# Softmax division in halves of two heads, low parts at new key blocks on GpSimd, and heads multiplied by their norm ahead of the split

## The diff under test

Each step's division is done as two halves of two heads, at kt = 7 and kt = 10 of the next step. In steps 2 to 4 GpSimd takes the low parts of nine fixed key blocks (before it took every other block of the running count: 8, 9 and 8). The heads are multiplied by their norm factor in one pass before they are split, so the second half of the output projection leaves PSUM with a single addition on VectorE; the multiplication into a tile of its own and the additions of it on GpSimd are gone. The norm's sums of squares come after the second tile of the pooled half instead of after the third. One weight tile's low part goes from GpSimd to VectorE.

```diff
-    OUT_AT, TAIL_AT, Q2_AT = 7, 8, 15
+    TAIL_AT, Q2_AT = 8, 15
+    OUT_AT = (7, 10)
     POOL_FROM = 8
+    POOL_AT = (0, 2, 5, 7, 8, 10, 11, 13, 15)
-    SUMS_AT = 2
+    SUMS_AT = 1
-    POOL_CUTS = (3, 4, 5)
+    POOL_CUTS = (3, 4)
-    MIX_READY = (1, 2, 5, 6)
         def on_pool(n):
-            return n >= POOL_FROM and n % 2 == 0
+            return n % 2 == 0 and n >= POOL_FROM if n < NKT else n % NKT in POOL_AT
...
# GpSimd
-            for b in range(OUT_PAIRS - 1):
-                pool.wait_ge(t_done, b + 1)
-                pool.wait_ge(base_done, b + 1)
-                pool.tensor_tensor(flat(x2, b), flat(x2, b), t_mix[:, b % 2, :], ALU.add).then_inc(x2_done, 1)
...
+            pool.wait_ge(sq2_done, 2)
+            pool.tensor_tensor(sum_x2[:], sq_x2[:, 0, :], sq_x2[:, 1, :], ALU.add).then_inc(sum2_done, 1)
+            pool.wait_ge(sq2_done, 3)
+            pool.wait_ge(sum2_done, 1)
+            pool.tensor_tensor(sum_x2[:], sum_x2[:], sq_x2[:, 0, :], ALU.add).then_inc(sum2_done, 1)
...
# TensorE, in out_half
-                                pe.wait_ge(mix_lo_done, MIX_READY[k])
+                                pe.wait_ge(mix_lo_done, k + 1)
...
# ScalarE
-            def mix_high(i):
-                k, t = PARTS[i]
-                split_hi(act, mix_hi[:, k, t], m.o_sb[:, k, t], g_mix[:, k:k + 1]).then_inc(mix_hi_done, 1)
+            def mix_high(k):
+                act.wait_ge(o_scaled_done, k // 2 + 1)
+                split_hi(act, mix_hi[:, k, :], o_scaled[:, k, :], g_mix[:, k:k + 1]).then_inc(mix_hi_done, 1)
...
             mixer_norm(ATTENTION)
+            for k in range(GROUPS):
+                mix_high(k)
...
# VectorE
-            def normalise(s):
+            def normalise(s, j):
                 qt, g = s // KV, s % KV
...
+                dve.reciprocal(rden[:, two], oT[HD:P, two]).then_inc(rden_done, 1)
+                dve.wait_ge(rden_done, 2 * s + j + 1)
                 for odd in range(2):
+                    head = slice((2 * j + odd) * P, (2 * j + odd + 1) * P)
+                    last = dve.tensor_tensor(m.o_sb[odd * HD:(odd + 1) * HD, 2 * g + j, qt * P:(qt + 1) * P], oT[0:HD, head],
                                              rden[:, head], ALU.mult)
...
+            def scale_heads(j):
+                by = rs_mix[:, ATTENTION, :].unsqueeze(1).broadcast_to([P, 2, OWN])
+                dve.tensor_tensor(o_scaled[:, pair(j), :], m.o_sb[:, pair(j), :], by, ALU.mult).then_inc(o_scaled_done, 1)
...
-                    if kt == OUT_AT - 1 and s:
-                        normalise(s - 1)
+                    if kt in OUT_AT and s:
+                        normalise(s - 1, OUT_AT.index(kt))
...
             mixer_reciprocal(POOLING)
             base(0)
+            base(1)
             mixer_reciprocal(ATTENTION)
-            for b in range(1, OUT_PAIRS):
-                base(b)
-            for w in range(HI, 2 * HI):
-                split_w(w)
+            scale_heads(0)
+            scale_heads(1)
+            for k in range(GROUPS):
+                mix_low(k)
+            split_w(HI + 1)
+            base(2)
+            base(3)
+            split_w(HI + 2)
+            split_w(HI + 3)
             for b in range(OUT_PAIRS):
                 dve.wait_ge(w_used, OUT_PAIRS + b + 1)
-                if b >= 2:
-                    dve.wait_ge(x2_done, b - 1)
-                scaled_half(t_mix[:, b % 2, :], WIDE + b, ATTENTION).then_inc(t_done, 1)
-                if b == OUT_PAIRS - 1:
-                    dve.wait_ge(t_done, OUT_PAIRS)
-                    dve.wait_ge(base_done, OUT_PAIRS)
-                    dve.tensor_tensor(flat(x2, b), flat(x2, b), t_mix[:, b % 2, :], ALU.add).then_inc(x2_last, 1)
+                dve.wait_ge(base_done, b + 1)
+                dve.tensor_tensor(flat(x2, b), ps[:, WIDE + b, :], flat(x2, b), ALU.add).then_inc(x2_done, 1)
```

More of the change, by code:

```diff
@@ L677, in attend_and_feed @@
     UP_X2 = X2_SUMS - UP
-    SUMS_AT = 2
+    SUMS_AT = 1
     ATTENTION, POOLING = 0, 1
-    POOL_CUTS = (3, 4, 5)
+    POOL_CUTS = (3, 4)
     LAST = GROUPS // 2
-    EARLY = [(0, slice(0, OWN)), (1, slice(0, OWN)), (2, slice(0, P)), (3, slice(0, P))]
-    LATE = [(2, slice(P, OWN)), (3, slice(P, OWN))]
-    PARTS = EARLY + LATE
-    MIX_READY = (1, 2, 5, 6)
     with ExitStack() as ctx:
@@ L719, in attend_and_feed @@
             h_lo = sb("h_lo", [P, KT, OWN], F32R)
-            t_mix = sb("t_mix", [P, 2, 2 * OWN])
             sq_x2 = sb("sq_x2", [P, 2, 2 * OWN])
+            o_scaled = sb("o_scaled", [P, GROUPS, OWN])
             sum_x2 = sb("sum_x2", [P, 2 * OWN])
@@ L753, in attend_and_feed @@
         w_hi_done, w_lo_done, w_used, pool_cut = sem("f_w_hi_done"), sem("f_w_lo_done"), sem("f_w_used"), sem("f_pool_cut")
-        last_rden, last_o = sem("f_last_rden"), sem("f_last_o")
         mix_hi_done, mix_lo_done = sem("f_mix_hi_done"), sem("f_mix_lo_done")
@@ L758, in attend_and_feed @@
         base_scaled, base_done = sem("f_base_scaled"), sem("f_base_done")
-        t_done, x2_done, x2_last, sq2_done, sum2_done = (sem("f_t_done"), sem("f_x2_done"), sem("f_x2_last"), sem("f_sq2_done"),
-                                                         sem("f_sum2_done"))
+        o_scaled_done, x2_done, sq2_done, sum2_done = (sem("f_o_scaled"), sem("f_x2_done"), sem("f_sq2_done"), sem("f_sum2_done"))
         ss2_done, sd2_done, rs2_done = sem("f_ss2_done"), sem("f_sd2_done"), sem("f_rs2_done")
@@ L804, in flat @@
             return x[:, pair(b), :].rearrange("p k n -> p (k n)")
[L806 to L810, removed]
         block = ctx.enter_context(nc.Block(no_gpsimd_drain=True))
@@ L1008, in x2_sums @@
                 last = OUT_PAIRS - 1
-                pe.wait_ge(sd_mix_done, 2)
                 pe.wait_ge(base_scaled, OUT_PAIRS)
-                pe.wait_ge(sum2_done, last)
+                pe.wait_ge(sum2_done, 2)
                 for j in range(2):
@@ L1104, in output @@
                 if s:
-                    act.wait_ge(o_done, s)
+                    act.wait_ge(o_done, 2 * s)
                 act.copy(oT[:], ps[:, VALUES, :]).then_inc(oT_done, 1)
@@ L1153, in square_x2 @@
                 if b >= 2:
-                    act.wait_ge(sum2_done, b - 1)
+                    act.wait_ge(sum2_done, 1)
                 act.activation(sq_x2[:, b % 2, :], flat(x2, b), ACT.Square).then_inc(sq2_done, 1)
@@ L1166, in _ @@
             mix_square(slice(LAST, GROUPS), slice(0, P))
-            for i in range(len(EARLY)):
-                mix_high(i)
             mixer_norm(POOLING)
             split_w(HI)
-            for i in range(len(LATE)):
-                act.wait_ge(last_o, i + 1)
-                mix_high(len(EARLY) + i)
+            act.wait_ge(o_done, 2 * STEPS)
             mix_square(slice(LAST, GROUPS), slice(P, OWN))
@@ L1180, in _ @@
                 split_w(2 * OUT_PAIRS + b)
-                x2_ready(act, b)
+                act.wait_ge(x2_done, b + 1)
                 x2_high(2 * b)
@@ L1234, in q_low @@
                                   ALU.subtract).then_inc(q_lo_done, 1)
-            def normalise(s):
+            def normalise(s, j):
                 qt, g = s // KV, s % KV
[L1238 to L1247, removed]
                 two = slice(j * OWN, (j + 1) * OWN)
                 if j == 0:
-                    dve.wait_ge(oT_done, STEPS)
-                dve.reciprocal(rden[:, two], oT[HD:P, two]).then_inc(last_rden, 1)
-                dve.wait_ge(last_rden, j + 1)
+                    dve.wait_ge(oT_done, s + 1)
+                    if s:
+                        dve.wait_ge(o_done, 2 * s)
+                dve.reciprocal(rden[:, two], oT[HD:P, two]).then_inc(rden_done, 1)
+                dve.wait_ge(rden_done, 2 * s + j + 1)
                 for odd in range(2):
                     head = slice((2 * j + odd) * P, (2 * j + odd + 1) * P)
-                    last = dve.tensor_tensor(m.o_sb[odd * HD:(odd + 1) * HD, LAST + j, OWN - P:OWN], oT[0:HD, head],
+                    last = dve.tensor_tensor(m.o_sb[odd * HD:(odd + 1) * HD, 2 * g + j, qt * P:(qt + 1) * P], oT[0:HD, head],
                                              rden[:, head], ALU.mult)
-                last.then_inc(last_o, 1)
+                last.then_inc(o_done, 1)
             def y_low(k):
@@ L1269, in split_w, with mix_low @@
                 dve.tensor_tensor(w_lo[w % HI], m.w_raw[:, w % RAW, :], w_hi[w % HI].bitcast(F32), ALU.subtract).then_inc(w_lo_done, 1)
[L1271 to L1274, removed]
+            def scale_heads(j):
+                by = rs_mix[:, ATTENTION, :].unsqueeze(1).broadcast_to([P, 2, OWN])
+                dve.tensor_tensor(o_scaled[:, pair(j), :], m.o_sb[:, pair(j), :], by, ALU.mult).then_inc(o_scaled_done, 1)
+            def mix_low(k):
+                dve.wait_ge(mix_hi_done, k + 1)
+                dve.scalar_tensor_tensor(mix_lo[:, k, :], o_scaled[:, k, :], g_mix[:, k:k + 1], mix_hi[:, k, :].bitcast(F32),
```

(21 more changed lines are left out.)

## What the kernel has to compute

```python
h = rmsnorm(h_res, norm_mix)
proj = h @ w_in                      # q (8 heads of 64), k and v (2 groups), u (512 pooled channels)
q = apply_axial_rope(rmsnorm(q, q_norm), cos, sin)
k = apply_axial_rope(rmsnorm(k, k_norm), cos, sin)
attn = rmsnorm(gqa_bidirectional(q, k, v), attn_out_norm)     # softmax(q k / 8) v, over 2064 keys
pool = rmsnorm(multiscale_pool(u, w_pool), pool_scale)
mixed = jnp.concatenate([attn, pool], axis=-1)
h_res = h_res + mixed @ w_out
h = rmsnorm(h_res, norm_ffn)
gu = h @ w_ffn_in
h_res = h_res + (silu(gu[..., :D_FF]) * gu[..., D_FF:]) @ w_ffn_down
return rmsnorm(h_res, norm_final)[:, N_META:]
```

## The kernel as it stood

| | before |
|---|---|
| time, median of 3 runs | 482.74 us (482.66 to 483.47) |
| the profiled execution's own time | 482.47 us |
| span of its slowest core | 480.4 us |
| TensorE matmul busy | 424.6 us (88%) |
| VectorE busy | 316.4 us (66%) |
| ScalarE busy | 263.6 us (55%) |
| GpSimd busy | 180.9 us (38%) |
| granted TensorE clock, 130 to 155, 155 to 180, 180 to 212, 212 to 244 us | 0.94, 1.00, 0.95, 0.89 |
| granted TensorE clock, 244 to 262, 262 to 285, 285 to 300 us | 1.00, 0.78, 1.00 |

### Profiler output for the unedited kernel

How to read it: one execution, slowest core, us unless ns; L and a number is a source line. 1 busy time by engine, 2 the same in 40 slices (tenths; PEclk the granted TensorE clock), 3 DMA queues, 4 the chain that set the end, 5 groups by cost and what they waited for, 6 DMA issues and landing times.

```text
span 480.4 us, 7360 instructions; the slowest of 8 cores (474.0 to 480.4 us)
## 1 busy us (share of the span) xinstructions
PE 424.6 (88%) x2866; PEld 380.1 (79%) x2866; DVE 316.4 (66%) x403; ACT 263.6 (55%) x434; POOL 180.9 (38%) x163
## 2 busy tenths in 40 slices
PE   3879879876799979998899589999999999999992
PEld 2669779863467756775689479999999999999991
DVE  5358587985596796857599866555555565556543
ACT  4497379735178766769582544444444444444441
POOL 0034867964845343437455711112121121211102
PEclk9979979995599998999799879999999999999997
DMA  7899978001910000000143427555555555553002
GB/s 210 235 309 341 340 261 246 2 0 34 276 66 1 0 0 2 0 1 0 44 133 103 160 87 209 188 181 192 195 179 179 193 197 177 181 189 115 1 1 88
DMA packets 21075, 63.87 MB, mean 133 GB/s; under 512 B 3088, under 2 KB 4368, under 8 KB 20144
## 3 DMA queue, kind: packets, MB, share of 16 engines
q1 hardware_dynamic: 21040, 63.40, 41.3%
HBM read 62.34 MB, written 1.05 MB: 132 GB/s over the span
## 4 chain that ended last, share of the span: by engine, by line
PE 57%; DVE 14%; issue 2%; POOL 2%; ACT 1%; DVEq 0%; ACTq 0%
PE ps L70 13%; PE ps L72 13%; PE ps L71 13%; DVE mx L1216 3%; PE ps L910 3%; DVE p_lo L788 3%; PE ps L944 3%; PE ps L935 2%; PE ps L945 2%; PE ps L946 2%; PE ps L936 2%; DVE rden L1239 1%; POOL x L871 1%; DVE mix_lo L1274 1%; DVE rden L1252 1%
## 5 line engine op out<-in xcount | busy, mean ns | idle before, releaser
L886 POOL TENSOR_TENSOR silu<-silu,rs 128x256 f32<-128x256 f32 x22 | 31.0, 1411 | 152.4 <-ACT silu L1192 152.4
L788 POOL TENSOR_TENSOR p_lo<-probs,p_hi 128x512 fp32r<-128x512 f32 (+1 forms) x30 | 40.3, 1345 | 58.8 <-ACT p_hi L65 58.8
L1092 ACT ACTIVATE probs<-ps 128x512 f32<-128x512 f32 (+1 forms) x68 | 40.6, 598 | 39.3 <-PE ps L936 38.6
L1216 DVE TENSOR_REDUCE mx<-ps 128x1 f32<-128x1024 f32 x32 | 38.7, 1218 | 15.0 <-PE ps L910 14.9
L65 ACT ACTIVATE rounded<-ws_raw 128x1024 fp32r<-128x1024 f32 x33 | 34.7, 1056 | 24.8 <-PE ps L72 24.8
L788 DVE TENSOR_TENSOR p_lo<-probs,p_hi 128x512 fp32r<-128x512 f32 (+1 forms) x38 | 32.1, 851 | 20.1 <-ACT p_hi L65 20.0
L65 ACT ACTIVATE p_hi<-probs 128x512 fp32r<-128x512 f32 (+1 forms) x68 | 42.1, 625 | 0.0
L70 PE MATMUL ps<-wkv_hi,rounded 128*128 128x256 f32 x112 | 33.1, 296 | 1.6 <-DVE x_lo L400 1.4
L65 ACT ACTIVATE k_st<-ws_raw 128x1024 fp32r<-128x1024 f32 x19 | 20.1, 1057 | 23.8 <-PE ps L72 23.8
L944 PE MATMUL ps<-p_hi,v_hi 128*128 128x512 f32 (+1 forms) x68 | 29.4, 433 | 4.1 <-DVE p_lo L788 3.7
L65 ACT ACTIVATE v_lo<-ws_raw 128x1024 fp32r<-128x1024 f32 x18 | 19.1, 1059 | 24.9 <-PE ps L72 24.9
(11 more groups left out here) (256 smaller groups left out, 1563.3 us busy)
## 6 DMA issues: line engine op xcount, KB each, us to landing
ws_raw<-in_w_stream SPq DMA_DIRECT2D x74, 512.0 KB, 3.5
x_tok<-in_x_tok SPq DMA_DIRECT2D x16, 512.0 KB, 10.8
ws_raw<-in_x_rest SPq DMA_DIRECT2D x7, 1024.0 KB, 15.5
ws_raw<-in_w_qu SPq DMA_DIRECT2D x16, 256.0 KB, 8.9
x_own<-in_x_own SPq DMA_DIRECT2D x4, 288.0 KB, 6.7
q_raw<-in_w_kv SPq DMA_DIRECT2D x2, 512.0 KB, 11.2
rope<-in_rope SPq DMA_DIRECT2D x1, 720.0 KB, 20.4
out_x<-y_out SPq DMA_DIRECT2D x2, 256.0 KB, 2.7
```

Of the source, the lines that this page charges most:

```text
L788: subtract(p_lo[0:r, n % RING, :], probs[0:r, n % P_RING, :], p_hi[0:r, n % RING, :].bitcast(F32), ALU.subtract).then_inc(pool_lo_done if ...
L1092: act.activation(probs[0:r, n % P_RING, :], ps[0:r, 4 + (g + kt) % 2, :], ACT.Exp, scale=SCALE).then_inc(exp_done, 1)
L1216: dve.tensor_reduce(mx[:, g, h, half:half + 1], ps[:, 2 * half:2 * half + 2, :].rearrange("p b n -> p (b n)"), AX.X, ALU.max).then_inc(chu ...
```

## A guess before measuring

TensorE was taken to set the end, waiting for VectorE where the change acts. The terms summed to 7 to 11 us; a little less was taken because ScalarE follows closely in the last step: 474.5 us, 468.5 to 480.5.

## On the chip

New time over old: 0.989, so faster.

The changed kernel takes 477.19 us (median of 4 runs, 476.07 to 478.72) against 482.85 us for the kernel before: a ratio of 0.989, with a 95% interval of 0.9863 to 0.9916. It is faster by about 5.7 us.

The account below looks back on a forecast made before the run.

Parts of the forecast that it names:

- Term 1: Attention steps: halving the division and moving low parts to GpSimd gives 4 to 5 us in the last, 1 to 3 before.
- The lower clock behind the stall: Last attention step: behind the 3.4 us wait TensorE runs at 0.43 us a matmul against 0.24, costing some 2.5 us.
- Term 2: Output projection to first feed-forward tile: one addition from PSUM replaces multiplication and addition, cutting the 7.3 us wait by 2 to 3.
- Term 3: Heads' norm before the output projection's second half: ends about when the pooled half does, near 257 us, under 1 us waiting.
- The rival: Head norm's chain ends 4 us or more late, GpSimd's paired low parts hold up steps; about 486 us, slower 0.08.

## Review

### Why the prediction was right or wrong

The direction and the range were right: 474.5 us with 468.5 to 480.5 was forecast, 477.2 measured, against 482.85 before. The sum behind it was not: its largest term was absent and a smaller one was twice its size. That the time lies in the range is luck as far as these two errors offset each other.

**The main cause of the gain** is the output projection: the heads are multiplied by their norm before they are split, so each pair of result tiles goes from PSUM into x2 in one VectorE addition. With this part alone, and attention as before, the ratio to the kernel before was 0.9888 (0.9852 to 0.9924), where the whole change has 0.989; with the attention part alone it was 1.003 (0.9978 to 1.0083). From the last copy of the attention output to the root of x2's norm, the median core went from 40.6 to 35.5 us (x2 is the sum behind the output projection).

**Term 1, attention (4 to 5 us in the last step, 1 to 3 in the two before): wrong.** The step that failed is that VectorE's division, cut in halves and put where VectorE has nothing else in that block, no longer holds TensorE up. I read a 3.4 us wait behind a 3.36 us reciprocal as the price of that one operation. But the division's work is the same in two pieces, and VectorE works without a gap from the division to the end of what TensorE waits for: a low part in the last step, the maximum of the next step's scores in the two before it. In the third step on core 7, before (the division's start and the maximum's last operation):

```profile
194.06 3.35 DVE L1239 RECIPROCAL rden<-oT 64x512 f32<-64x512 f32 x1
...
204.21 1.05 DVE L1229 TENSOR_TENSOR q_raw<-q_raw,mx_all 128x4 f32<-128x4 f32 x1
```

and after:

```profile
195.25 1.75 DVE L1225 RECIPROCAL rden<-oT 64x256 f32<-64x256 f32 x1
...
206.44 0.17 DVE L1210 TENSOR_TENSOR q_raw<-q_raw,mx_all 128x4 f32<-128x4 f32 x1
```

That is 11.2 us from the first start to the last end before, and 11.4 after. On this core TensorE waited 1.3 us in that step before (0.8 and 0.5) and 2.2 after. Giving GpSimd back its old list of low parts, with the halves kept, took step 3 from 28.7 to 26.9 us (27.4 before), so the halves alone brought 0.5 us there and the new list cost 1.8. The count of low parts on each engine is the same with both lists in that step; with the new one GpSimd makes low parts beside two VectorE operations, which take 1.04 and 1.57 us instead of 0.58 and 0.77.

In the last step the longest wait went from 3.4 to 2.8 us. For the key block that takes the division's first half I had counted low parts and maxima only; in the last step two splits of the pooled result, 2.37 us, stand behind that half, ahead of the low part that TensorE waits for. A wait of 2.6 us stayed, at the step's end, when two additions on GpSimd were left out and the operations in front of it became shorter, and it grew to 4.2 us in three pieces when the pooled splits were moved to later blocks. Rearranging the work moved the wait. Why these steps do not get shorter is not settled: the amount of VectorE's work is one account, but no run took work away from VectorE alone; that its operations get longer beside GpSimd is the other, which the third step bears out and which no run removed for a whole step.

**The lower clock behind the stall (about 2.5 us, within those 4 to 5): not got back,** since the stall stayed. TensorE still runs at 0.43 us a matmul behind it in the kernel after, where 0.23 is the pace at the higher clock.

**Term 2, the output projection (2 to 3 us): the mechanism was right, the size was not; it gave 5.1.** I counted that a multiplication and an addition per pair of result tiles become one addition. On core 7 VectorE's run over the four tile pairs, splits between them included, went from 15.0 to 10.2 us. Moving the additions of before from GpSimd to VectorE, and nothing else, took it to 13.3: so 1.7 us was the trip over GpSimd (its additions took 1.3 to 2.3 us; ScalarE waited for them, and VectorE for ScalarE), and 3.1 us are left, which go with the passage through a tile of its own: a multiplication and an addition per pair (0.68 and about 1.0 us) where there is now one addition of 0.68. These 3.1 us were not taken apart; the earlier norm and the weight split that moved to VectorE came in the same edit. Most of the rest is TensorE's clock: behind the last low part of x2 TensorE's matmuls, 19 records in either kernel, take 4.5 us at a granted clock of 0.61 before and 3.6 at 0.76 after. In the last part of the stage, from 24.0 us behind the copy of the attention output to the root of x2's norm, TensorE's windows on core 7 before and after (engines' busy time and counts, then clock, DMA share, GB/s) are:

```profile
263.23:279.93 16.70, 9.57 (x43) 8.14 (x43) 11.70 (x15) 8.44 (x15) 7.71 (x6) 0.69 0.40 130
```

```profile
266.72:277.88 11.16, 8.69 (x53) 8.08 (x53) 8.69 (x13) 6.42 (x12) 3.26 (x2) 0.85 0.64 217
```

TensorE stands idle for 7.1 of 16.7 us before and 2.5 of 11.2 after, and its granted clock is 0.69 and 0.85 of 2.4 GHz. For this stage I had not priced the matmuls that run at 1.2 GHz behind the wait.

**Term 3, the heads' norm ahead of the second half (under 1 us of waiting): nearly right.** TensorE waits 1.7 us for the squares of the heads, but not for the split heads, and VectorE's first operation on the second half's result comes 21.4 us after the attention output, against 21.2 before. The rival, a norm chain that ends 4 us late and gives about 486 us, did not come.

### What to carry to other kernels

A long operation in front of a wait is its price only if the engine has gaps to put it in: add up the engine's work from that operation to the one that is waited for, each operation at the time it takes beside the other engines, and if there is no idle time in it, expect that cutting or moving the operation moves the wait. A factor per token that is applied behind a product can be applied to its operand, if it is ready while another product runs; it then leaves the path on which the next stage waits. Judge such a change by stage on every core: two terms, one missing and one doubled, can add up to a time within the range.

### What the runs showed of the hardware

Some VectorE operations that read two operands from SBUF became two to seven times as long while GpSimd worked: a low part took 1.57 us and 0.77 in another order of the same work, a product of the division 2.0 and 0.28. The clearest case is the last division, on core 7 of the kernel after (start, duration; two products, of which one takes 0.28 us in the half before):

```profile
247.52 2.29 DVE L1229 TENSOR_TENSOR o_sb<-oT,rden 64x128 f32<-64x128 f32 x2
```

while GpSimd made a weight's low part on the same core:

```profile
246.99 2.37 POOL L858 TENSOR_TENSOR rounded<-ws_raw,rounded 128x1024 fp32r<-128x1024 f32 x1 [2.01 <-ACT rounded L65]
```

GpSimd's operation ended at 249.36, and the two products at 249.81; the squares and TensorE's 1.7 us wait for them come behind. In the kernel before, two of the heads' low parts took 2.6 us each beside such work of GpSimd (0.48 in the kernel after), and TensorE did not wait there. Reciprocals of 256 elements, with one operand, kept to 1.74 to 1.76 us in every place, and operations with one of their inputs in PSUM and 512 elements, x2's among them, to 0.67 to 0.69 us. The Trainium skill, page "SBUF — State Buffer", section "Who interferes with whom", says that a VectorE instruction with two SBUF inputs contends with a GpSimd instruction that reads SBUF, that the shared ports are an exclusive lock, and that issue order decides which of the two blocks. The trace agrees: GpSimd's operation started first, and the first product took about 2.0 us instead of 0.28 (2.29 less 0.28) and ended 0.2 us behind it.

The clock after a wait is not the same on all cores: with the 2.2 us wait of step 3 in the kernel after on every core, that step took 28.1 to 28.3 us on four cores and 29.1 to 29.2 on the other four; the granted clock over it is 1.00 on core 4, of the first group, and 0.94 on core 7, of the second.
